# FFN 1's gate and up projections in passes 1 to 10 as seven block products for eight, in three PSUM banks each

## The edit

From pass 1 on, gate and up of a pass are each taken as a 2 by 2 block product: the contraction is split into even and odd chunks of 128, the hidden features into two tiles, the tokens into two halves. Seven products of 512 contraction rows (4 chunks, 12 matmuls) replace eight, by the Winograd form of Strassen's scheme. The sums of weight blocks are made by POOL in every pass; the sums of input blocks are made once, in pass 0. Three PSUM banks serve the chain of a projection: banks are read by ACT and DVE between the products that add into them. Pass 0 is computed plainly, in all eight banks, token half 1 first. The last pass's down rows come after all its products. The input lies in a buffer that FFN 1 now overwrites, and `xT` is loaded again for the residual (`x_back`). Weights are rounded in pieces of 128x512 (`op`) in a ring of seven.

```diff
+A11, S2, A12, S3, S1, A22, S4 = range(7)
+B11, T2, B21, T3, T1, T4, B22 = range(7)
+PRODUCTS = 7
+PAIRED = KC // 2
+B12 = T4
+PLAIN_BLOCK = {(0, 0): B11, (1, 0): B21, (0, 1): B12, (1, 1): B22}
+RING = 7
+GATE, UP = 0, 1
+PIECES = 2
+FFN1_OPS = 12 + 18 * LAST
...
+    def op_source(t, n):
+        if t == 0 and n < 8:
+            c, part, i = n // 4, n % 4 // 2, n % 2
+            u = 2 * c + i
+            return chunked(raw(u)[:, part * HALF:(part + 1) * HALF]), u, None
+        d = n - (8 if t == 0 else 2 * PRODUCTS)
+        if d >= 0:
+            u = 6 * t + 4 + d % 2
+            return chunked(raw(u)[:, d // 2 * HALF:(d // 2 + 1) * HALF]), u, None
+        m, i = divmod(n, PRODUCTS)
+        if i in (A11, A12, A22):
+            u = 6 * t + m + (2 if i == A22 else 0)
+            return raw(u).rearrange("p (j a n) -> p j a n", j=PAIRED, a=2)[:, :, 0 if i == A11 else 1, :], u, None
+        place, nth = {S1: (0, 1), S2: (1, 2), S3: (2, 3), S4: (1, 4)}[i]
+        return chunked(s_raw[:, place, :]), None, 8 * (t - 1) + 4 * m + nth
+    def op_slot(t, n):
+        i = op_at(t, n) % RING
+        return r_hi[:, i, :], r_lo[:, i, :]
+    def act_op(act, t, n):
+        before = op_at(t, n) - RING
+        if before >= 0:
...
+            act.wait_ge(sums_made, nth)
+        else:
+            act.wait_ge(raw_loaded[raw_slot(u)], 16 * loads_to(u))
+        act.activation(chunked(op_slot(t, n)[0]), src, ACT.Copy).then_inc(hi_ready, 1)
+    def dve_op(dve, t, n):
+        dve.wait_ge(hi_ready, rounds_of(op_at(t, n)))
+        hi, lo = op_slot(t, n)
+        dve.tensor_tensor(chunked(lo), op_source(t, n)[0], chunked(hi).bitcast(F32), ALU.subtract).then_inc(lo_ready, 1)
+    PIECE_COLS = [slice(0, 2 * P), slice(2 * P, 4 * P), slice(4 * P, 8 * P)]
...
+    def pool_sums(pool, t, m):
+        first, second = [raw(6 * t + m + 2 * c).rearrange("p (j a n) -> p j a n", j=PAIRED, a=2) for c in range(2)]
+        a11, a12, a21, a22 = [x[:, :, a, :] for x in (first, second) for a in range(2)]
+        s1, s2, s3 = [chunked(s_raw[:, i, :]) for i in range(3)]
+        made = 8 * (t - 1) + 4 * m
+        at0 = PRODUCTS * m
+        for c in range(2):
+            u = 6 * t + m + 2 * c
+            pool.wait_ge(raw_loaded[raw_slot(u)], 16 * loads_to(u))
+        def freed(i):
+            if m == UP:
+                pool.wait_ge(lo_ready, rounds_of(op_at(t, i)))
+            elif t > 1:
+                pool.wait_ge(lo_ready, rounds_of(op_at(t - 1, PRODUCTS + i)))
+            else:
+                pool.wait_ge(sq_pooled, adds(2))
+        freed(S1)
+        pool.tensor_tensor(s1, a21, a22, ALU.add).then_inc(sums_made, 1)
+        freed(S4)
+        pool.wait_ge(sums_made, made + 1)
+        pool.tensor_tensor(s2, s1, a11, ALU.subtract).then_inc(sums_made, 1)
+        pool.tensor_tensor(s3, a11, a21, ALU.subtract).then_inc(sums_made, 1)
+        pool.wait_ge(sums_made, made + 2)
+        pool.wait_ge(lo_ready, rounds_of(op_at(t, at0 + S2)))
+        pool.tensor_tensor(s2, a12, s2, ALU.subtract).then_inc(sums_made, 1)
+    NORM_ORDER = [1, 0, 2, 4, 3, 5]
     NTH = {k: n for n, k in enumerate(NORM_ORDER)}
-    SHARED = [0, 2, 4, 5]
+    SHARED = [2, 4, 5]
     def norm_bank(k):
-        return 7 - k % 2
+        return {0: 1, 1: 6}.get(k, 7 - k % 2)
...
     def squares(k, c):
+        if k == 1:
+            return sq_first[:, (T2, T3)[c // PAIRED], c % PAIRED, :]
+        if k == 0:
+            return sq_first[:, T1, c, :] if c < PAIRED else c_raw[:, c - PAIRED, :] if c < KC - 1 else s_raw[:, 0, :]
         return half(sq_buf if k in (2, 3) else fT, c, k % 2)
...
     def pool_residual(pool, h):
+        pool.wait_ge(x_back[h], 16)
         for c in range(KC):
...
+    def pool_d(pool, j):
+        for h in range(2):
+            pool.wait_ge(*x_in(h, 2 * j))
+        pool.tensor_tensor(x_raw[:, T1, j, :], half(x_first, 2 * j, 1), half(x_first, 2 * j, 0), ALU.subtract).then_inc(d_made, 1)
+    def act_e(act, j):
+        act.activation(x_raw[:, T3, j, :], half(x_first, 2 * j, 1), ACT.Copy, scale=gain_of("ffn1_pre_g", 2 * j)).then_inc(e_made, 1)
+    def dve_t3_t2(dve, j):
+        even, odd = [gain_of("ffn1_pre_g", 2 * j + a) for a in range(2)]
+        dve.wait_ge(e_made, j + 1)
+        dve.scalar_tensor_tensor(x_raw[:, T3, j, :], half(x_first, 2 * j + 1, 1), odd, x_raw[:, T3, j, :],
+                                 ALU.mult, ALU.subtract).then_inc(t3_made, 1)
+        dve.wait_ge(t3_made, j + 1)
+        dve.scalar_tensor_tensor(x_raw[:, T2, j, :], half(x_first, 2 * j, 0), even, x_raw[:, T3, j, :],
+                                 ALU.mult, ALU.add).then_inc(t2_made, 1)
...
+    def dve_t4(dve, j):
+        dve.wait_ge(first_done, 4)
+        dve.wait_ge(t2_made, j + 1)
+        dve.scalar_tensor_tensor(x_raw[:, T4, j, :], half(x_first, 2 * j + 1, 0), gain_of("ffn1_pre_g", 2 * j + 1), x_raw[:, T2, j, :],
+                                 ALU.mult, ALU.subtract).then_inc(t4_made, 1)
...
+    H_ORDER = [[(0, 1), (0, 0), (1, 1), (1, 0)]] + [[(0, 0), (1, 1), (1, 0), (0, 1)]] * LAST
+    FIRST_BANKS = {(0, 1): (0, 1), (0, 0): (2, 3), (1, 1): (4, 5), (1, 0): (6, 7)}
+    X_BANK, Y_BANK, Z_BANK = (2, 3), (0, 4), (1, 5)
+    PRODUCT_BANK = [X_BANK, Y_BANK, X_BANK, Y_BANK, Z_BANK, Y_BANK, Z_BANK]
+    OPENS = [True, True, False, False, True, False, False]
+    def down_ring(t):
+        return [2, 3, 0, 1] if t == 0 else [6, 7, 0, 1] if t < LAST else [3, 4, 6, 5]
+    def down_rows(t):
+        if t == LAST:
+            return [(h, m) for h in range(2) for m in range(KC)]
+        return [(h, 4 * g + m) for g in range(2) for h in ((1, 0) if t == 0 else (0, 1)) for m in range(4)]
+    def h_nth(t, c, h):
+        return 4 * t + H_ORDER[t].index((c, h)) + 1
+    def chain_nth(t, m):
+        return 2 * (t - 1) + m + 1
...
+    def pe_first(pe_, c, h, after_step=None):
+        banks = FIRST_BANKS[c, h]
+        for k in range(KC):
+            part = 2 * (k // PAIRED)
+            i, j = first_place(h, k)
+            if c == 0:
+                pe_.wait_ge(ulo_ready, 8 * (1 - h) + k + 1)
+            if h == 1:
+                for m in (GATE, UP):
+                    pe_.wait_ge(lo_ready, m + 1 if c == 0 and k < 2 else rounds_of(4 * c + part + m))
+            for m in (GATE, UP):
+                w = [x[:, k % PAIRED * P:(k % PAIRED + 1) * P] for x in op_slot(0, 4 * c + part + m)]
+                for s, (a, b) in enumerate(passes(w, [x[:, i, j, :] for x in (x_hi, x_lo)])):
+                    mm = pe_.matmul(PS[:, banks[m], :], a, b, start=(k == 0 and s == 0), stop=(k == KC - 1 and s == 2))
+                if h == 0 and k % PAIRED == PAIRED - 1:
+                    mm.then_inc(product_done, 1)
+                if h == 1 and k == KC - 1:
+                    mm.then_inc(first_done, 1)
             if after_step is not None:
-                after_step(KC * i + k)
...
+    def pe_product(pe_, t, m, i):
+        bank = PRODUCT_BANK[i][m]
+        e = chain_nth(t, m)
+        if m == GATE and i == 0 and t == 1:
+            pe_.wait_ge(f_kept, 13)
+        if m == GATE and i == 1:
+            pe_.wait_ge(f_kept, 16 * t - 1)
+        if m == GATE and i == 4:
+            pe_.wait_ge(f_kept, 16 * t)
+        if i == 2:
+            pe_.wait_ge(p1_kept, e)
+        if i == 3:
+            pe_.wait_ge(u2_made, e)
+        if i == 5:
+            pe_.wait_ge(u3_made, e)
+        if i == 6:
+            pe_.wait_ge(c22_made, e)
+        if t == 1 and i in T_ORDER:
+            pe_.wait_ge(tlo_ready, PAIRED * (T_ORDER.index(i) + 1))
+        pe_.wait_ge(lo_ready, rounds_of(op_at(t, PRODUCTS * m + i)))
+        for j in range(PAIRED):
+            w = [x[:, j * P:(j + 1) * P] for x in op_slot(t, PRODUCTS * m + i)]
+            for s, (a, b) in enumerate(passes(w, [x[:, i, j, :] for x in (x_hi, x_lo)])):
+                mm = pe_.matmul(PS[:, bank, :], a, b, start=(OPENS[i] and j == 0 and s == 0), stop=(j == PAIRED - 1 and s == 2),
+                                skip_group_check=True)
+        mm.then_inc(product_done, 1)
+    def pe_down(pe_, t, r0, r1, early, before=None):
+        ring = down_ring(t)
+        at0 = 8 if t == 0 else 2 * PRODUCTS
+        def part(r, c):
+            h, m = down_rows(t)[r]
+            if r >= 4 and c == 0:
+                pe_.wait_ge(f_kept, 16 * t + r - 3)
+            if t == 0 and r == 0 and c == 0:
+                pe_.wait_ge(hlo_ready, 3)
+            if t == LAST and c == 0 and r in (1, 3):
+                pe_.wait_ge(c21_made if r == 1 else c12_made, chain_nth(t, UP))
+            if r % 4 == 0 or c == 0 and r == r0:
+                pe_.wait_ge(hlo_ready, h_nth(t, c, h))
+                pe_.wait_ge(lo_ready, rounds_of(op_at(t, at0 + 2 * (m // 4) + c)))
+            w = [x[:, m % 4 * P:(m % 4 + 1) * P] for x in op_slot(t, at0 + 2 * (m // 4) + c)]
             for s, (a, b) in enumerate(passes(w, [half(x, c, h) for x in (h_hi, h_lo)])):
```

(294 more changed lines are left out.)

402 lines of the change are left out of this document (226 added, 176 removed).

## The program it belongs to

```python
def _rmsnorm(x, g):
    return x * rsqrt(mean(x * x, -1) + EPS) * g

def _swiglu(u, wg, wu, wd):
    return (silu(u @ wg) * (u @ wu)) @ wd

f = _swiglu(_rmsnorm(h, ffn1_pre_g), ffn1_w_gate, ffn1_w_up, ffn1_w_down)   # 1024 x 1024, D_FF = 2816
h = h + 0.5 * _rmsnorm(f, ffn1_post_g)
u = _rmsnorm(h, mix_pre_g)
proj = u @ w_in      # then sparse attention, gated linear attention, w_out, FFN 2, a gated embedding
```

## The kernel as it stood

| | value |
| --- | --- |
| median of 3 runs | 1141.39 us (1138.85 to 1141.77) |
| profiled execution, the slowest core's span | 1152.1 us |
| spans of the cores in it | 1124.1 to 1152.1 us |
| PE busy | 1115.3 us, 97% |
| DVE busy | 586.8 us, 51% |
| ACT busy | 336.8 us, 29% |
| POOL busy | 67.0 us, 6% |
| DMA | 103.91 MB, mean 90 GB/s |

### One profiled run, no edit

The page is one execution under the profiler, slowest core; times in us unless marked ns, Lnnn a source line. Parts: engine busy times, 40 slices in busy tenths (PEclk is TensorE's granted clock), DMA queues, the critical chain, the costliest instruction groups (busy, mean ns, idle before and its releaser), DMA issues. The chain is left out here.

```text
span 1152.1 us, 12540 instructions; the slowest of 8 cores (1124.1 to 1152.1 us)
## 1 busy us (share of the span) xinstructions
PE 1115.3 (97%) x5132; PEld 917.2 (80%) x5132; DVE 586.8 (51%) x778; ACT 336.8 (29%) x468; POOL 67.0 (6%) x60
## 2 busy tenths in 40 slices
PE   7999999999999999999999999799999999989986
PEld 6888888888888888888888888678898785867865
DVE  6572534435352534426253535966422433689885
ACT  6510111010110111011101114541222333578775
POOL 2300000000000000000000002752000000000000
PEclk8999999999999999999999999889888789999998
DMA  8121212012011212112021210103342103499991
GB/s 257 55 74 37 73 37 74 37 37 73 9 65 37 73 37 72 39 37 71 3 74 37 74 37 1 37 19 97 106 151 91 55 9 109 163 294 322 327 339 68
DMA packets 30794, 103.91 MB, mean 90 GB/s; under 512 B 3576, under 2 KB 3856, under 8 KB 30480
## 3 DMA queue, kind: packets, MB, share of 16 engines
q1 hardware_dynamic: 30592, 103.06, 27.5%
q10 hardware_dynamic: 144, 0.05, 0.0%
HBM read 102.57 MB, written 0.52 MB: 89 GB/s over the span
## 5 line engine op out<-in xcount | busy, mean ns | idle before, releaser
L526 PE MATMUL PS<-u_hi,w_hi 128*128 128x512 f32 x704 | 276.0, 392 | 3.3 <-DVE u_lo L500 3.1
L526 PE MATMUL PS<-u_lo,w_hi 128*128 128x512 f32 x704 | 275.1, 391 | 0.0
L526 PE MATMUL PS<-u_hi,w_lo 128*128 128x512 f32 x704 | 274.9, 390 | 0.0
L377 ACT ACTIVATE w_hi<-w_raw 128x1024 fp32r<-128x1024 f32 x118 | 120.6, 1054 | 329.2 <-PE PS L547 196.9
L381 DVE TENSOR_TENSOR w_lo<-w_raw,w_hi 128x1024 fp32r<-128x1024 f32 x118 | 145.6, 1265 | 28.4 <-ACT w_hi L377 27.8
L526 PEld LDWEIGHTS PS<-u_hi,w_hi 128*128 128x128 f32 x704 | 132.8, 189 | 31.4 <-issue 3.2
L526 PEld LDWEIGHTS PS<-u_hi,w_lo 128*128 128x128 f32 x704 | 132.8, 189 | 27.9
L526 PEld LDWEIGHTS PS<-u_lo,w_hi 128*128 128x128 f32 x704 | 132.9, 189 | 27.4
L613 DVE TENSOR_TENSOR fT<-fT,PS 128x512 f32<-128x512 f32 x160 | 107.3, 686 | 75.1 <-PE PS L547 75.1
L547 PE MATMUL PS<-h_hi,w_hi 128*128 128x512 f32 x352 | 138.3, 393 | 6.0 <-DVE h_lo L602 6.0
L547 PE MATMUL PS<-h_lo,w_hi 128*128 128x512 f32 x352 | 137.7, 391 | 0.0
(11 more groups left out here) (258 smaller groups left out, 1281.4 us busy)
## 6 DMA issues: line engine op xcount, KB each, us to landing
w_raw<-in_weights SPq DMA_DIRECT2D x118, 512.0 KB, 4.7
w_more<-in_weights SPq DMA_DIRECT2D x56, 512.0 KB, 11.8
xT<-in_xt SPq DMA_DIRECT2D x8, 512.0 KB, 12.2
w<-in_cmp_w SPq DMA_DIRECT2D x16, 256.0 KB, 3.0
early_gains<-in_early_gains SPq DMA_DIRECT2D x1, 1536.0 KB, 7.9
late_gains<-in_late_gains SPq DMA_DIRECT2D x1, 1024.0 KB, 10.8
out<-h_tok SPq DMA_DIRECT2D x2, 256.0 KB, 2.2
w<-in_cmp_w SPq DMA_DIRECT2D x1, 128.0 KB
```

Of the source, the lines that this page charges most:

```text
L377: act.activation(w_hi[:, u % SLOTS, :], raw(u), ACT.Copy).then_inc(hi_ready, 1)
L526: mm = pe_.matmul(PS[:, 2 * i + c, :], a, b, start=(k == 0 and s == 0), stop=(k == KC - 1 and s == 2))
```

## Expected

In FFN 1's passes TensorE alone was taken to set the pace. 1141 - 54 (matmuls) + 4 (chain) + 12 (pass 0) + 10 (end) = 1113 us; likeliest 1111 us, as pass 0 may hide more, range 1097 to 1127.

## Timing with the edit

The kernel now needs 0.91% more time.

The changed kernel took 1153.18 us, the median of four runs, beside 1141.43 us for the kernel before: a ratio of 1.0091, with a 95% interval of 1.0064 to 1.0118. It is slower by about 0.9%. Repeated in a later comparison it stood at 1.0070 (1.0047 to 1.0093).

What follows compares the result with a forecast made beforehand.

Steps and rivals of the forecast that it cites:

- a wait that disappears: At the end of FFN 1: a 6.0 us wait of PE goes away, taken off the cost there.
- The matmuls removed, minus 54 us: Ten passes of FFN 1: 24 matmuls fewer in each, 240 x 0.2256 = 54 us, all on the path.
- 4 us of waits for the chain: All ten passes: bank reads mostly hide behind products; 4 us, mainly where last h blocks meet POOL's sums for the next pass.
- The rival by which PE waits 0.5 us at every product: PE waits for DVE's bank read at each of 140 products, adding 70 us, giving 1181 us; chance of slower 0.05.
- Pass 0, forecast plus 12 us: Input sums, norm adds and h blocks crowd DVE and POOL; PE waits for second norm and h: 12 us.
- The forecast priced the effect for the passes: In the passes, DVE's SBUF operations beside POOL took 1.13 and 1.61 us; may add 5 to 8 us of DVE time.
- The end of FFN 1, forecast plus 16 us less 6 us: Half 0's norm and residual lose their cover: about 13 us plus 3, less the 6.0 us wait: 10 us.
- plus 3 of later waits: At the end of FFN 1: 3 us of later waits, beside about 13 us from DVE's work per chunk.
- DVE's inputs of half 0 follow each other about every 2.6 us: End of FFN 1: keep, scaling and input take DVE 2.6 us a chunk, against 1.36 us of six matmuls; about 13 us.

## Review

### Why the prediction was wrong

The forecast was 1111 us, range 1097 to 1127, with 0.92 for faster. Measured were 1153.18 us against 1141.43 us, slower by 0.9%.

**The main cause.** Passes 1 to 10 gained nearly what was forecast, and the two edges of FFN 1 gave back more than twice what was forecast for them: TensorE (PE) waited there for work of ACT, DVE and POOL that no matmuls covered any more, and ran its next matmuls at half clock. On core 2, 53.7 us came out of the stretch from pass 1 to the first feature tile of the mixing stage, for a forecast of 54 less 4 of new waits plus 6 of a wait that disappears, 56 us. Pass 0 and its start grew by 27.0 us, for a forecast of 12. The seam, the stretch from the first feature tile to the first token tile of the mixing stage, grew by 31.1 us (72.8 to 103.9 us), for a forecast of 16.

**The matmuls removed, minus 54 us, and 4 us of waits for the chain.** The count of matmuls was right and lay on the path; the 4 us were too few. On core 2 nine of the passes took 65.28 us each before and 60.8 us on average after, 4.4 us less for 5.4 us of matmuls: the chain costs some 0.8 us in most passes, 1.7 us in one, and about 10 us in ten passes. PE was shown busy for 578.19 of 582 us at a clock of 1.00, so these are gaps of fractions of a microsecond. The last pass shortened from 76.2 to 62.5 us, since the 6.0 us wait and the slower matmuls behind it went as well. The reading of each bank hides behind a product of 2.7 us for the most part. The rival by which PE waits 0.5 us at every product did not occur: that would be 7 us a pass.

**Pass 0, forecast plus 12 us, measured plus 27.0 us.** The forecast's 12 us were two waits of PE, for the second norm and for h before the down rows. Both came (5.8 and 8.9 us on core 2, 14.7 us together); a third of 4.9 us inside the down rows and the half clock behind the waits were left out, so the term was less than half of what it is. With all sums and splits of the input blocks left out, the kernel took 1131.69 us (ratio 0.9930, against 1.0070 for the changed kernel repeated on another chip and 1.0091 in its first measurement, each against the kernel before on its own chip), and pass 1 began 14.6 us earlier than in that repetition, 12.6 us earlier than in the first execution: about half of pass 0's loss. Why they cost so much is read from the groups view of core 2, 56 to 64 us, first DVE, then POOL:

```profile
L531 DVE TENSOR_TENSOR r_lo<-w_raw,r_hi 128x512 fp32r<-128x512 f32 x3 | 5.1, 1760 | 0.0
L772 DVE TENSOR_TENSOR x_lo<-x_raw,x_hi 128x512 fp32r<-128x512 f32 x2 | 3.4, 1747 | 0.0
...
L734 POOL TENSOR_TENSOR x_raw<-x_first 128x512 f32<-128x512 f32 x4 | 6.8, 1720 | 0.0
```

Beside POOL's differences of input blocks an operation of DVE on two SBUF tiles took 1.75 us; later, with POOL idle, the same operation took 0.68 us (at 83.66 us). The forecast priced the effect for the passes, where it was hidden, and not for pass 0, where DVE leads. DVE's timeline on core 2 shows what waited behind it (start, us):

```profile
52.12 6.78 DVE L772 TENSOR_TENSOR x_lo<-x_raw,x_hi 128x512 fp32r<-128x512 f32 x4
58.83 5.13 DVE L531 TENSOR_TENSOR r_lo<-w_raw,r_hi 128x512 fp32r<-128x512 f32 x3
63.88 0.15 DVE L668 SCALAR_TENSOR_TENSOR eps_rms<-rms 128x4 f32<-128x4 f32 x1
...
67.01 4.79 DVE L770 SCALAR_TENSOR_TENSOR x_lo<-x_raw,vec,x_hi 128x512 fp32r<-128x512 f32 x4 [2.89 <-ACT x_hi L758]
71.72 0.68 DVE L909 TENSOR_TENSOR sg<-PS,rb 128x512 f32<-128x512 f32 x1
...
77.99 0.69 DVE L901 TENSOR_TENSOR h_lo<-sg,h_hi 128x512 fp32r<-128x512 f32 x1 [0.70 <-ACT h_hi L896]
78.60 2.73 DVE L752 SCALAR_TENSOR_TENSOR x_raw<-x_first,vec,x_raw 128x512 f32<-128x512 f32 x4
```

The down rows need the h that ends at 78.7 us; PE started them at 78.8 us after a wait of 8.9 us, which the waits view calls "issue". Then they wait for DVE to read their banks. Finishing h ahead of the splits of input sums on ACT and DVE (1142.9 us, 1.0041) cut the one wait from 8.9 to 4.2 us and raised the other from 4.9 to 8.3 us: that fits the amount of work on these engines leading, more than one place in it. Of pass 0's loss about 15 us stay when the sums are left out (pass 1 then begins at 98.3 us, for 83.2 us before the change). PE's waits of 5.8 us for the norm and 4.2 us before the down rows are among them. A run that shared the norm's adds with DVE did not remove the first (8.5 us), so its worth was not shown, and what causes these 15 us stays open.

The Trainium skill, "SBUF — State Buffer", section "Who interferes with whom", states that a DVE instruction with two SBUF inputs contends with a GpSimd instruction that reads SBUF, while one with at most one SBUF input outside the 2-port modes does not. The traces agree: 0.68 us went to 1.75 us with two SBUF inputs, while five of DVE's additions with one input from PSUM that ran beside a POOL operation (core 2, 704 to 721 us) took 0.68 us, no more than their average of 0.683 us over the kernel.

**The end of FFN 1, forecast plus 16 us less 6 us, measured plus 31.1 us from the first feature tile on; the 6 us went in the last pass.** The forecast's 16 us were 13 us from DVE's pace of 2.6 us a chunk for half 0, against 1.36 us of matmuls, "plus 3 of later waits". Eight chunks at these figures give 10 us, not 13. The pace was right: DVE's inputs of half 0 follow each other about every 2.6 us. It cost PE four waits, 5.3 us in all. The step that failed is the 3 us of later waits: they are 17.9 us. The norm of the new input starts only when half 0's last input is made (9.7 us of wait for its sum, core 2), its square root comes on ACT behind the squares of half 1 (4.8 us), and the sum of half 1 behind that (3.1 us, and 0.3 us for one more). Before the change the waits there were these (PE, 690 to 850 us, core 2; the first lies ahead of the seam, the last behind it):

```profile
PE PS L547 <- DVE h_lo L602: 6.0, 1, 6.0
PE PS L448 <- DVE fT L438: 2.7, 2, 2.1
PE PS L1110 <- ACT h_tok L700: 1.2, 1, 1.2
```

ACT now rounds four weight units ahead of half 1's squares, where before only one of them came ahead, and stood 7.24 us for the load of one, whose buffer DVE had not yet read. With ACT's order alone put back the kernel took 1136.42 us (0.9984, for 1.0070) and the stretch 95.7 us; with 21.7 us of useless matmuls put back beside half 0's norm alone the stretch took 90.4 us; with both 78.0 us, against 72.8 us before and 103.8 us in the changed kernel repeated. So these two, ACT's order and the cover that the old last pass gave by computing half 1's gate and up after half 0's down rows, make 26 of the seam's 31 us. With both edits the stretch ahead of the seam lost some 5 us beyond the added matmuls, so from pass 1 to the first token tile 20 us were won back. Moving only PE's norm matmuls later did not help (1.0083, the seam 105.9 us). The reload of the input did not hold the seam up: it was issued at 696.2 us and had landed by 713 us, and the first residual that reads it came at 717.2 us, behind DVE's scaling.

**The clock, in no term.** The time lost at the waits is more than their own length. On core 2 the windows view of the seam after:

```profile
720.00:730.00 10.00, 5.54 (x14) 2.63 (x12) 10.00 (x13) 3.39 (x5) 6.14 (x5) 0.74 0.00 1
730.00:740.00 10.00, 3.01 (x7) 1.67 (x6) 6.44 (x7) 7.34 (x12) 4.29 (x4) 0.50 0.00 0
740.00:750.00 10.00, 5.57 (x20) 4.85 (x20) 5.65 (x5) 2.77 (x5) 2.10 (x2) 0.56 0.16 52
750.00:760.00 10.00, 3.25 (x14) 3.06 (x14) 0.18 (x1) 4.29 (x9) 8.63 (x7) 0.61 0.00 0
760.00:770.00 10.00, 9.74 (x38) 9.01 (x39) 2.86 (x6) 0.72 (x4) 1.39 (x2) 0.54 0.01 2
```

After the idle stretches the clock stands at or near 0.50, the lower of its two levels (1.2 of 2.4 GHz), and in pass 0 the matmuls from 59.1 to 62.5 us, behind the norm's wait, follow every 0.427 us for 0.227 us. The seam grew by 31.1 us while its waits grew by about 20.5 us (23.2 less 2.7 us); the other 10.6 us are, by this subtraction, the same matmuls taking longer: most of it the lower clock (0.80 on average over the seam for 0.98 before), a part the last matmul of each burst running out before a wait. The Trainium skill, "TensorE: Matmul & The Clock Gate", section "HAM oscillation — how this bites in real kernels", describes idle gaps that leave the next matmuls at half clock; the rows above agree.

**What stays open.** About half of pass 0's loss, as said above. By the first token tile core 2 was 4.4 us behind (5.5 us by the medians of eight cores), and the timed ratio says 8 to 10 us on the slowest core; the stages behind it run the same code at clocks that differ between cores and executions, and no run separates that.

### What to carry to other kernels

A change that takes matmuls out of a steady loop is paid for at the loop's edges: list what its first and last pass must now do on the other engines before and after the products, and add up every operation of those engines there, at the duration it has beside GpSimd (here 1.75 us for 0.68 us). Where the last iteration's order gave cover to the next stage's norm and inputs, count that whole chain through every engine to the next stage, including what stands in program order between its links. Price a wait of some microseconds on TensorE above its length, since the matmuls behind it ran at half clock here.

### What the runs showed of the hardware

- Three PSUM banks that DVE and ACT read between the products adding into them cost TensorE 0.8 us of gaps in most passes of 60.7 us, about 1 us on average (core 2); the spacing of matmuls stayed at 0.227 us, with DVE at 63% and POOL at 18% of the stretch.
- Useless matmuls can be partly free: 21.7 us of them, with half 0's work reordered beside them, cost some 8 us of the kernel's time (ratio 1.0144 for 1.0070), and the clock of the stretch from 695 to 830 us was 0.89 for 0.85 on core 2.
